# Output stages of an encoder layer: the root of the first half on ScalarE and VectorE, and each tile's scaling behind the next tile's residual step and root

### Which function is being tuned?

```python
def _layer(x, norm_g, w_in, b_gate, conv_w, w_attn_out, w_conv_out, w_o):
    hn = _rmsnorm(x, norm_g)
    proj = jnp.einsum('bsd,de->bse', hn, w_in)
    ...
    gates = jax.nn.sigmoid(g + b_gate)
    g_a, g_c = jnp.split(gates, N_BRANCH, axis=-1)
    merged = g_a * a + g_c * c
    return x + jnp.einsum('bsd,de->bse', merged, w_o)

def _rmsnorm(x, g):
    xf = x.astype(jnp.float32)
    y = xf * lax.rsqrt(jnp.mean(xf * xf, axis=-1, keepdims=True) + RMS_EPS) * g.astype(jnp.float32)
    return y.astype(x.dtype)

def reference(...):
    ...
    y_prompt = _rmsnorm(hp, final_g)   # hp: the layer's output, D_MODEL = 1024 wide
```

### Which lines change?

The first half's tiles take the root as the second half's did: square root on ScalarE, reciprocal on VectorE. In both halves a tile's scaling and store are recorded after the next tile's load, products, residual step and root. In the second half the scalings of tiles 13 and 14 are recorded inside the last tile: the first behind its 512-column piece, the second behind the addition of the pieces' sums.

```diff
         def out_tile(h, p, b0):
+
             xb, row0 = out_load(h, p)
             xt = xb.cols(0, 1024)
             for nh in range(2):
                 out_product(bankv[b0 + nh].cols(0, 512), p, 512 * nh, 512)
             stt(xt, bank2[b0].cols(0, 1024), 0.5, xt, ALU.mult, ALU.add)
-            if h:
-                ms, rs = stat_pair()
-                act(jk3.cols(0, 1024), xt, AF.Square, scale=1.0 / 32, accum=ms)
-                sqrt_recip(ms, rs, eps)
-            else:
-                rs = rms_stat(xt, jk3.cols(0, 1024))
-            stt(xt, xt, rs, fgV[h].cols(0, 1024), ALU.mult, ALU.mult)
-            dma("sp" if h else "pool", bass.AP(y_d, (row0 - 1024) * D, [[16 * D, 128], [1, D]]), xt.a, [xt],
-                [dram_ref("y", row0)], 1.7)
-
-        def out_last(p, banks):
+            ms, rs = stat_pair()
+            act(jk3.cols(0, 1024), xt, AF.Square, scale=1.0 / 32, accum=ms)
+            sqrt_recip(ms, rs, eps)
+
+            def scaled():
+                stt(xt, xt, rs, fgV[h].cols(0, 1024), ALU.mult, ALU.mult)
+                dma("sp" if h else "pool", bass.AP(y_d, (row0 - 1024) * D, [[16 * D, 128], [1, D]]), xt.a, [xt],
+                    [dram_ref("y", row0)], 1.7)
+            return scaled
+
+        def out_last(p, banks, waiting):
...
                 act(jk3.cols(0, n), xh, AF.Square, scale=1.0 / 32, accum=ms)
                 part.append((ms, rs))
+                if c0 == 0:
+                    waiting[0]()
             (m0, r0), (m1, _), (m2, rs) = part
             R.add("dve", [lambda e: e.tensor_scalar(out=r0.a, in0=m0.a, scalar1=m1.a, scalar2=EPS, op0=ALU.add,
                                                     op1=ALU.add)], 0.1, [m0, m1], [r0])
+            waiting[1]()
             sqrt_recip(m2, rs, r0)
...
+        late = []
         for h in range(NHALF):
...
                 for p in range(16):
                     R.tag = "out%d.%d" % (h, p)
-                    out_tile(h, p, (2, 6)[p % 2])
+                    late.append(out_tile(h, p, (2, 6)[p % 2]))
+                    if p:
+                        late.pop(0)()
                     if p == 12:
                         s0()
                     if p >= 4:
                         nxt.pop(0)()
+                late.pop(0)()
                 while nxt:
                     nxt.pop(0)()
             else:
                 load_vec(fgvec, fgV[1])
                 for p in range(15):
-                    out_tile(h, p, 2 * (p % 4))
-                out_last(15, (6, 7, 0))
+                    late.append(out_tile(h, p, 2 * (p % 4)))
+                    if 0 < p < 14:
+                        late.pop(0)()
+                out_last(15, (6, 7, 0), late)
```

### Where does the old version spend its time?

How to read it: one execution, slowest core, us unless ns; L and a number is a source line. 1 busy time by engine, 2 the same in 40 slices (tenths; PEclk the granted TensorE clock), 3 DMA queues, 4 the chain that set the end, 5 groups by cost and what they waited for, 6 DMA issues and landing times.

```text
span 1485.0 us, 30487 instructions; the slowest of 8 cores (1479.5 to 1485.0 us)
## 1 busy us (share of the span) xinstructions
PE 1455.2 (98%) x13179; PEld 847.5 (57%) x13221; DVE 858.4 (58%) x1133; ACT 672.5 (45%) x1030; POOL 190.9 (13%) x352
## 2 busy tenths in 40 slices
PE   7999999999999999999999999999999999999998
PEld 5656765665665544444455767768676444444443
DVE  4677464365284598654454448456384697443357
ACT  5466555565465322433222556566564321222234
POOL 4252000000001002122033100100000100000000
PEclk8999999999999999999999999999999999999999
DMA  9573234144044133899285523533333333222157
GB/s 228 149 179 84 58 70 77 19 96 60 10 97 79 17 70 73 155 149 195 49 281 142 128 60 66 85 65 54 75 52 37 65 50 64 29 36 43 22 184 269
DMA packets 109993, 138.15 MB, mean 93 GB/s; under 512 B 69362, under 2 KB 69394, under 8 KB 109860
## 3 DMA queue, kind: packets, MB, share of 16 engines
q0 software_dynamic: 27728, 54.65, 22.5%
q1 hardware_dynamic: 82132, 81.56, 21.6%
HBM read 145.97 MB, written 23.66 MB: 114 GB/s over the span
## 4 chain that ended last, share of the span: by engine, by line
PE 93%; DMA 3%; DVE 1%; ACT 1%; issue 1%; POOL 0%; SPq 0%; DVEq 0%; POOLq 0%; ACTq 0%
PE ps L449 84%; PE ps L461 8%; DMA Y<-xw 3%; DVE Y L413 1%; PE ps L476 1%; ACT Y L400 0%; ACT Y L436 0%; POOL stat L602 0%; SPq L484 0%; POOL stat L423 0%; ACT hnT L436 0%; DVE Y L404 0%; SPq L480 0%; DVE hnT L437 0%; DVE Y L437 0%
## 5 line engine op out<-in xcount | busy, mean ns | idle before, releaser
L449 PE MATMUL ps<-hnT,wbf 128*128 128x512 bf16 (+4 forms) x5648 | 1027.2, 339 | 9.0 <-ACT Y L436 3.7
L449 PEld LDWEIGHTS ps<-hnT,wbf 128*128 128x128 bf16 x5648 | 523.6, 98 | 449.6 <-ACT Y L436 4.8
L400 ACT ACTIVATE Y<-ps 128x1024 bf16<-128x1024 f32 (+1 forms) x292 | 241.7, 873 | 200.0 <-PE ps L449 139.7
L436 ACT ACTIVATE Y<-ps 128x512 bf16<-128x512 f32 (+2 forms) x339 | 200.1, 594 | 285.4 <-PE ps L449 267.2
L404 DVE TENSOR_TENSOR Y<-ps,Y 128x512 f32<-128x512 f32 (+1 forms) x196 | 125.7, 673 | 250.3 <-PE ps L461 229.2
L413 DVE SCALAR_TENSOR_TENSOR Y<-Y,ps 128x512 f32<-128x512 f32 x192 | 131.0, 685 | 173.3 <-PE ps L449 141.2
L480 POOL DMA_DIRECT2D wbf<-wblk x160 | 87.3, 547 | 919.5 <-PE ps L449 889.1
L400 ACT ACTIVATE Y<-ps,cf 128x512 f32<-128x512 f32 x128 | 87.1, 686 | 216.3 <-PE ps L449 201.4
L404 DVE TENSOR_TENSOR Y<-Y,et 128x1024 bf16<-128x1024 bf16 x192 | 130.3, 684 | 15.9 <-ACT Y L400 11.6
L461 PEld LDWEIGHTS ps<-Y 64*128 64x128 bf16 x4640 | 114.4, 94 | 33.5 <-issue 28.3
L400 ACT ACTIVATE Y<-Y 128x1024 bf16<-128x1024 f32 (+3 forms) x83 | 85.9, 1035 | 97.6 <-DVE Y L413 65.1
(11 more groups left out here) (47 smaller groups left out, 402.5 us busy)
## 6 DMA issues: line engine op xcount, KB each, us to landing
wbf<-wblk POOLq DMA_DIRECT2D x160, 256.0 KB, 4.8
Y<-xw SPq DMA_DIRECT2D x56, 512.0 KB, 8.0
Y<-xw SPq DMA_DIRECT2D x48, 256.0 KB, 6.8
y<-Y POOLq DMA_DIRECT2D x16, 512.0 KB, 4.6
y<-Y SPq DMA_DIRECT2D x15, 512.0 KB, 6.1
Y<-wblk POOLq DMA_DIRECT2D x16, 256.0 KB, 6.5
et<-etab SPq DMA_DIRECT2D x8, 384.0 KB, 5.6
cv<-Y SPq DMA_DIRECT2D x4, 768.0 KB, 5.4
```

The costliest lines, as they stand in the source:

```text
L400: R.add("act", [lambda e: e.activation(out=out.a, in_=in_.a, func=func, scale=scale, **kw)], c_act(in_.n) + (0.2 if accum is not None else ...
L436: return e.activation(out=out.a, in_=in_.a, func=AF.Copy)
L449: fns = [(lambda e, m=m: e.matmul(m[0].a, lhsT=m[1].a, rhs=m[2].a, start=m[3], stop=m[4])) for m in mms]
```

### How fast was the old version?

| | before |
|---|---|
| time, median of three runs | 1490.86 us |
| profiled execution, its own time | 1486.66 us |
| its span, slowest core (4); all cores | 1485.0 us; 1479.5 to 1485.0 us |
| TensorE matmul busy | 1455.2 us (98%) |
| VectorE, ScalarE, GpSimd busy | 858.4 (58%), 672.5 (45%), 190.9 us (13%) |
| chain that ended last | PE 93%, DMA 3%, DVE 1%, ACT 1%, issue 1% |

### Faster or slower?

Change in run time: -0.35%.

The changed kernel took 1484.17 us (median of seven runs) against 1489.36 us for the kernel before (also seven): a ratio of 0.9965 with a 95% interval of 0.9955 to 0.9976, that is 5.2 us less (3.6 to 6.7).

A forecast was written before the change was run, and what follows sets the result against it. TensorE was taken to bound both output stages, so only its gaps and the tail behind the last matmul could give time back. The terms 2.4 + 0.7 - 0.6 + 0.4 = 2.9 us gave 1487.9 us, range 1484.5 to 1491.5.

The forecast's parts named there:

- term of 0.6 us lost to a table load behind the first output stage: Before the exponentials at 822.90, ScalarE reloads their table (1.28 us) in 2.89 us of idle time; half counted, 0.6 us lost.
- a wait of TensorE that was taken to stay: Behind the exponentials at 822.90, TensorE already waits 0.67 us for an eviction; the reload's cost was put there.
- TensorE's gap of 2.42 us goes, worth 2.4 us: Near the first output stage's end, TensorE's wait for VectorE, itself delayed 3.80 us by GpSimd's root, should go: 2.4 us.
- The residual step ahead of the preceding scaling helps: First output stage: with the root on ScalarE and VectorE, this order should help remove TensorE's wait; both together 2.4 us.
- Slow matmuls behind the gap, 0.7 us: Sixteen matmuls behind the first-stage gap took 3.42 us on core 4, 1.92 on core 1; of 1.5 us, 0.7 counted.
- The load at the start of the stage, taken to be hidden: At the first output stage's start, ScalarE's load of the square root's table, 1.28 us in the second half, is hidden.
- The tail, 0.4 us sooner: Second stage's end: addition of sums at 1480.34, recorded ahead of a 1.28 us scaling, comes up to 0.6 sooner; 0.4 counted.

### Why the prediction missed on the size

The prediction was 1487.9 us, 2.9 us less, in a range of 1484.5 to 1491.5; measured were 1484.17 us, 0.3 us below the range and 5.2 us less than the kernel before. The step that failed most is the term of 0.6 us lost to a table load behind the first output stage, put on top of a wait of TensorE that was taken to stay: no loss is seen there, and 0.85 us was gained. The main mechanism was right: TensorE had waited 2.42 us for VectorE, which had waited for a root on GpSimd. The change is faster because it takes the root off GpSimd: with the root moved and nothing recorded later, the kernel took 1484.81 us, a ratio of 0.9974 (0.9963 to 0.9986), and every core's timing matched the full change to 0.02 us between the first output stage and the second. With the later recording alone it took 1488.62 us, a ratio of 0.9997 (0.9985 to 1.0009).

- *TensorE's gap of 2.42 us goes, worth 2.4 us.* Right: at least 2.56 us came back on every core, 76.91 to 74.35 us where no matmuls were slow. The cause is narrower than "GpSimd's root is slow". One root stood behind a store issue in GpSimd's queue, and that issue began 2.78 us after its data. VectorE waited 3.80 us for the root with a scaling, the residual step stood behind the scaling, and TensorE needed that step's bank. Moving that one store behind the root, root still on GpSimd, removed the gap on all eight cores, at a ratio of 0.9975 (0.9963 to 0.9987).
- *The residual step ahead of the preceding scaling helps.* Wrong. This part of the diff changes only the order of recording, and the scheduler starts whatever can start first; with the later recording alone the scaling still stood ahead of the residual step, as the scheduler's rule had let one expect. Forcing the order by a dependency, with the root on GpSimd, gave 1486.69 us, and a wait of 1.42 us stood at the next eviction behind a late root.
- *Slow matmuls behind the gap, 0.7 us.* Right as a mean, too small for the slowest core. In the profile before, sixteen matmuls behind the gap took 2.62 to 3.42 us on five cores, at a granted clock of 0.89 to 0.93 over 806 to 822 us, and 1.92 us on the other three, at 1.00, the 2.4 GHz level; a mean below 1.00 holds some time at the 1.2 GHz level, and the gap was the idle time ahead of it. The excess is 0.8 us over all cores and 1.5 us on core 4. Where the gap was gone they were gone too.
- *A table load half exposed, 0.6 us lost, when ScalarE goes back from square roots to exponentials.* This step failed, with the wrong sign. The load ran at 818.20 to 819.48 us, began before the first scores were computed (818.81), and the exponentials started 0.68 us after the first score matmul, against 0.67 before. At the same place 0.85 us was gained: TensorE's 0.67 us wait for an eviction behind the exponentials vanished. The scheduler, given earlier roots, had put another projection ahead of the one that waited, so that 48 matmuls run without a break where two groups of 16 had stood around the wait, and it had put the two evictions behind the exponentials (824.72 before) on VectorE (819.73 and 821.33). With the store moved and the old order kept on all other engines, that wait stayed and the 0.85 us was not gained; which of the two, the matmuls or the evictions, removed it was not separated. That the load itself was free was close: by the 0.67 us the scores came at about 819.48, just as it ended (an estimate from these rows). The load at the start of the stage, taken to be hidden, was: in the changed kernel TensorE of core 4 waited for nothing from 738 to 826 us.
- *The tail, 0.4 us sooner.* Wrong: the last stretch, 56.4 to 56.8 us in either kernel, did not move, as its order did not; a step of the last tile still stands behind the same scaling.

With these sizes the sum is 2.6 + 0.85 = 3.4 us on a core without slow matmuls and 4.9 us on core 4, the slowest of the profile before; the measured 5.2 us (3.6 to 6.7) fits the upper part. Term by term, core 4 gave 0.2 us more than predicted for the gap, 0.8 more for the slow matmuls, 1.45 more for the load and what stands behind it, and 0.4 less for the tail. Of the miss in absolute time, 1.5 us lay in the starting point: the prediction was counted from a median of 1490.86 us over three runs, and seven runs gave 1489.36. That part is chance: counted from 1490.86, the gain of 5.2 us would have led to 1485.7, inside the range. (1490.86 - 2.9 is 1488.0, and not 1487.9.)

The Trainium skill, "ScalarE: Activation LUTs", section "What ACT_TABLE_LOAD costs", gives about 1283 ns for the load and 2.66 us for a whole switch of sets with a drain. The load agrees with the 1.28 us here. The rest does not: in the changed kernel the first square root started at 748.18 us, 1.29 us after its load began at 746.89, and the exponentials at 819.49, 0.01 us after theirs ended. The measurement decides, and no drain is seen here.

Left open: why that one store issue began 2.8 us after its data, when the others took about 0.6. It did so in the kernel before, in the changed one (809.33 to 812.10 us) and in all four experiments, where the moved store counted from the root ahead of it. On all eight cores of all six profiles it is the 114th of GpSimd's 194 DMA issues. In the kernel before it waits for its own scaling alone, so another wait in the program is not the reason; the profile names no cause, and no run tried to remove it.

### What carries over to other kernels?

Where an engine's queue carries both a small result that others wait for and DMA issues that wait for others, read the order in that queue first: here putting one issue behind the result removed the same gap as taking the result to another engine (76.91 us of the stage became 74.32 and 74.35). If a scheduler stands between source and program, compare the built order before crediting a reordering: a place in the source is only a wish, and here it moved one store issue and gained nothing (a ratio of 0.9997). A late value holds whatever stands behind its consumer; here bringing one victim forward handed 1.42 us of wait to the next.

### What was not expected of the hardware?

In the first output stage of the changed kernel the switch back to the exponential's table cost nothing visible: the 1.28 us load ran ahead of an ACTIVATE whose data were not there yet, so it hid in ScalarE's idle time. And the same gap of 2.4 us was followed by slow matmuls on five of eight cores in the profile before, and on one of eight (2.48 us for sixteen) in the kernel with the later recording alone, whose gap was 2.41 us: this part of a gap's price was not the same in these two executions.
